# Row pitch of the weight stream in DRAM, and contiguous x quarters and half slots

## What was changed

All slots but the first two and the last move into a DRAM tensor whose rows lie 8704 bytes apart (8192 of data, 512 of zeros that no load reads). The halves of the first two slots and of the last slot become six tensors of 128 rows of 4096 bytes without gaps. The last slot's halves are also reordered, so that a partition's row of a half is one run of 4096 bytes in DRAM and in SBUF where it had been four runs of 1024; the matmuls read the new places. The quarters of x (128 rows of 4096 bytes, before at a pitch of 16384) lie without gaps.

```diff
--- before.py
+++ after.py
@@ -52,6 +52,7 @@
 JT = 4
 ROUNDS = D_FF // (JT * P)
 SLOT = 2048
+PITCH = SLOT + P
 
 MAGIC = 12582912.0
 PI = float(np.pi)
@@ -136,7 +137,7 @@
         self.wait()
 
 
-def build(nc, stream, xt_in, x_own, vecs, consts, picks, onehot, table, lam_in, dt_in, b_in, c_in, bglu_in, gatew_in, w2_in,
+def build(nc, stream, ends, xt_in, x_own, vecs, consts, picks, onehot, table, lam_in, dt_in, b_in, c_in, bglu_in, gatew_in, w2_in,
           ffn_gain, fin_gain, out):
     bias_copies = nc.dram_tensor("bias_copies", [OWN, HEADS, SPAN], F32, kind="Internal").ap()
 
@@ -393,7 +394,7 @@
                         sp.wait_ge(half_used, 2 * SPLIT.index(place("v", free[1])) + 2)
                     else:
                         slot_used(sp, free[1])
-                sp.dma_start(ring[b][:], stream[i]).then_inc(slot_in[b], 16)
+                sp.dma_start(ring[b][:], stream[i - 2, :, 0:SLOT]).then_inc(slot_in[b], 16)
 
             def load_b(n):
 
@@ -402,18 +403,18 @@
             sp.dma_start(vec[:], vecs[:, :]).then_inc(vec_in, 16)
 
             def load_x(n):
-                sp.dma_start(xt[:, 4 * n:4 * n + 4, :], xt_in[:, 4 * n:4 * n + 4, :]).then_inc(x_in[n], 16)
+                sp.dma_start(xt[:, 4 * n:4 * n + 4, :], xt_in[n]).then_inc(x_in[n], 16)
 
 
             half_slot = SLOT // 2
             load_x(0)
-            sp.dma_start(ring[0][:, 0:half_slot], stream[0, :, 0:half_slot]).then_inc(first_half_in[0], 16)
+            sp.dma_start(ring[0][:, 0:half_slot], ends[0]).then_inc(first_half_in[0], 16)
             load_x(1)
-            sp.dma_start(ring[0][:, half_slot:], stream[0, :, half_slot:]).then_inc(slot_in[0], 16)
+            sp.dma_start(ring[0][:, half_slot:], ends[1]).then_inc(slot_in[0], 16)
             load_x(2)
             load_x(3)
-            sp.dma_start(ring[1][:, 0:half_slot], stream[1, :, 0:half_slot]).then_inc(first_half_in[1], 16)
-            sp.dma_start(ring[1][:, half_slot:], stream[1, :, half_slot:]).then_inc(slot_in[1], 16)
+            sp.dma_start(ring[1][:, 0:half_slot], ends[2]).then_inc(first_half_in[1], 16)
+            sp.dma_start(ring[1][:, half_slot:], ends[3]).then_inc(slot_in[1], 16)
             sp.dma_start(cst[:], consts[:, :]).then_inc(cst_in, 16)
             for i in range(2, SLOTS - 1):
                 if i == place("u", 4):
@@ -458,9 +459,8 @@
             last_b, (_, before) = TAKES[SLOTS - 1]
             slot_used(sp, before)
             for n in range(2):
-                to, of = (t.rearrange("p (j h c) -> p j h c", j=JT, h=2)[:, :, n]
-                          for t in (ring[last_b][:], stream[SLOTS - 1]))
-                sp.dma_start(to, of).then_inc(slot_in[last_b] if n else last_half_in, 16)
+                sp.dma_start(ring[last_b][:, half_slot * n:half_slot * (n + 1)], ends[4 + n]
+                             ).then_inc(slot_in[last_b] if n else last_half_in, 16)
 
             for n in range(2):
                 c = slice(COLS // 2 * n, COLS // 2 * (n + 1))
@@ -1762,7 +1762,7 @@
                 c = slice(COLS // 2 * n, COLS // 2 * (n + 1))
                 for j in range(JT):
                     last = mm(ps[OWN * j:OWN * (j + 1), 7, c], ff_t[:, ROUNDS - 1, P - OWN:],
-                              slot(SLOTS - 1)[:, COLS * j + c.start:COLS * j + c.stop], start=False, stop=(n == 1))
+                              slot(SLOTS - 1)[:, COLS // 2 * (JT * n + j):COLS // 2 * (JT * n + j + 1)], start=False, stop=(n == 1))
             last.then_inc(whole_used, 1)
             row_sums(1)
 
@@ -1828,8 +1828,11 @@
     parts["ffn"] = gu.transpose(5, 1, 3, 2, 4, 0, 6).reshape(8 * ROUNDS, P, SLOT)
     parts["down"] = a["w_ffn_down"][0].reshape(JT, ROUNDS, P, SLOT).transpose(1, 0, 2, 3).reshape(JT * ROUNDS, P, SLOT)
     slots = np.stack([parts[kind][n] for kind, n in STREAM])
-    slots[0:2] = slots[0:2].reshape(2, P, 2, SLOT // 2).transpose(2, 1, 0, 3).reshape(2, P, SLOT)
-    return slots
+    first = slots[0:2].reshape(2, P, 2, SLOT // 2).transpose(2, 0, 1, 3).reshape(4, P, SLOT // 2)
+    last = slots[-1].reshape(P, JT, 2, COLS // 2).transpose(2, 0, 1, 3).reshape(2, P, SLOT // 2)
+    rows = np.zeros((SLOTS - 3, P, PITCH), np.float32)
+    rows[:, :, 0:SLOT] = slots[2:-1]
+    return rows, np.concatenate([first, last])
 
 
 def kernel(**inputs):
@@ -1856,7 +1859,8 @@
 
     gw = a["w_in"][0][:, 3584:].reshape(KT, P, NKV, R, 3)[..., [1, 2, 0]]
     gw = gw.transpose(1, 0, 3, 2, 4).reshape(P, KT, JT, 12)
-    shared = dict(stream=weight_stream(a), vecs=vecs, picks=group_picks(), onehot=bucket_rows(), table=a["rpb_table"], lam=lam,
+    rows, ends = weight_stream(a)
+    shared = dict(stream=rows, ends=ends, vecs=vecs, picks=group_picks(), onehot=bucket_rows(), table=a["rpb_table"], lam=lam,
                   dt=a["ssm_log_dt"][0].reshape(GROUPS, 1), b=b, c=c, bglu=bglu, gatew=gw,
                   w2=np.stack([a["cmp_w2_k"][0], a["cmp_w2_v"][0]], axis=1),
                   ffn_gain=a["ffn_norm"][0].reshape(JT, COLS), fin_gain=a["final_norm"].reshape(JT, COLS))
@@ -1866,11 +1870,11 @@
         end = OWN * (core + 1)
         seen = np.concatenate([np.zeros((SEQ - end, D), np.float32), x[:end]])
         own = x[end - OWN:end].reshape(OWN, JT, COLS).transpose(1, 0, 2).reshape(P, COLS)
-        maps.append(dict(shared, xt=np.ascontiguousarray(seen.reshape(SEQ, KT, P).transpose(2, 1, 0)),
+        maps.append(dict(shared, xt=np.ascontiguousarray(seen.reshape(SEQ, 4, KT // 4, P).transpose(1, 3, 2, 0)),
                          x_own=np.ascontiguousarray(own), consts=constants(core)))
 
     nc = _bacc.Bacc("TRN2", target_bir_lowering=False, num_devices=CORES)
-    order = ["stream", "xt", "x_own", "vecs", "consts", "picks", "onehot", "table", "lam", "dt", "b", "c", "bglu", "gatew", "w2",
+    order = ["stream", "ends", "xt", "x_own", "vecs", "consts", "picks", "onehot", "table", "lam", "dt", "b", "c", "bglu", "gatew", "w2",
              "ffn_gain", "fin_gain"]
     args = [nc.dram_tensor(n, maps[0][n].shape, F32, kind="ExternalInput").ap() for n in order]
     out = nc.dram_tensor("out", (P, COLS), F32, kind="ExternalOutput").ap()
```

## The program it belongs to

```python
h = rms_norm(x, attn_norm[l])
proj = h @ w_in[l]
u, q, kc, vc, ks_, vs_, kw, vw, gates = jnp.split(proj, IN_SPLITS, axis=-1)
y_ssm = s5_glu(u, ...)
y_nsa = nsa_mixer(q, kc, vc, ks_, vs_, kw, vw, gates, ...)
x = x + jnp.concatenate([y_ssm, y_nsa], axis=-1) @ w_out[l]
h = rms_norm(x, ffn_norm[l])
x = x + swiglu(h, w_ffn_gate[l], w_ffn_up[l], w_ffn_down[l])
...
return rms_norm(x, final_norm)

def swiglu(h, w_gate, w_up, w_down):     # D_FF = 5632
    return (jax.nn.silu(h @ w_gate) * (h @ w_up)) @ w_down
```

## Where the time went without the edit

| | us |
|---|---|
| time, median of 3 runs | 635.58 (635.07 to 637.26) |
| span of the profiled core (slowest of 8) | 631.6 |
| spans of the 8 cores | 624.1 to 631.6 |
| TensorE matmul busy | 450.7 (71%) |
| VectorE busy | 165.3 (26%) |
| ScalarE busy | 116.5 (18%) |
| GpSimd busy | 112.3 (18%) |

### Profiler output for the unedited kernel

The page is one execution under the profiler, slowest core; times in us unless marked ns, Lnnn a source line. Parts: engine busy times, 40 slices in busy tenths (PEclk is TensorE's granted clock), DMA queues, the critical chain, the costliest instruction groups (busy, mean ns, idle before and its releaser), DMA issues.

```text
span 631.6 us, 8766 instructions; the slowest of 8 cores (624.1 to 631.6 us)
## 1 busy us (share of the span) xinstructions
PE 450.7 (71%) x3824; PEld 233.7 (37%) x3824; DVE 165.3 (26%) x275; ACT 116.5 (18%) x205; POOL 112.3 (18%) x173
## 2 busy tenths in 40 slices
PE   2999989998796698656656655666656665566555
PEld 2999979797365353312211111222211100000000
DVE  3877759999471421000000000000000000000000
ACT  4836663353212332000000000000000100000000
POOL 4799986830011000000000000000000000000000
PEclk9999988899997798955575555555565655555566
DMA  8999939989999999999999999999999999999992
GB/s 226 348 328 328 331 129 290 340 298 316 321 298 350 346 345 342 338 326 348 343 348 341 341 327 332 345 347 341 330 342 341 342 344 344 336 335 343 340 341 106
DMA packets 31375, 203.04 MB, mean 321 GB/s; under 512 B 3665, under 2 KB 5649, under 8 KB 7912
## 3 DMA queue, kind: packets, MB, share of 16 engines
q1 hardware_dynamic: 30392, 201.29, 94.6%
q0 software_dynamic: 256, 0.56, 0.4%
q10 hardware_dynamic: 688, 0.62, 0.3%
HBM read 201.61 MB, written 0.85 MB: 321 GB/s over the span
## 4 chain that ended last, share of the span: by engine, by line
DMA 59%; PE 17%; POOL 8%; DVE 7%; issue 4%; ACT 3%; SPq 1%; DVEq 0%; POOLq 0%; ACTq 0%
DMA ring<-stream 59%; PE ps L1318 17%; POOL tmp L476 3%; POOL ang L476 2%; DVE low L966 2%; DVE part L966 1%; POOL w_t L476 1%; DVE bu L966 1%; ACT up L683 1%; PE ps L1321 1%; POOL rows_f L476 1%; POOL pow_in L476 1%; DVE bu L1250 1%; DVE agg L1092 1%; SPq L405 0%
## 5 line engine op out<-in xcount | busy, mean ns | idle before, releaser
L1318 PE MATMUL ps<-ring,h_t 128*32 128x256 f32 x1408 | 151.2, 580 | 90.1 <-DMA ring<-stream 88.7
L1318 PE MATMUL ps<-ring,ff_t 128*32 128x512 f32 (+1 forms) x360 | 82.1, 1005 | 52.0 <-DMA ring<-stream 52.0
L1318 PEld LDWEIGHTS ps<-ring,h_t 128*32 128x32 f32 x1408 | 51.0, 149 | 184.3 <-DMA ring<-stream 127.2
L1318 PE MATMUL ps<-h_parts,w_hi 128*128 128x256 f32 x512 | 71.6, 294 | 0.2 <-ACT w_hi L683 0.2
L1318 PEld LDWEIGHTS ps<-h_parts,w_hi 128*128 128x128 f32 x512 | 67.6, 201 | 3.8 <-ACT w_hi L683 1.6
L966 DVE TENSOR_TENSOR ff<-ps,sg 128x128 f32<-128x128 f32 x11 | 3.2, 292 | 242.5 <-ACT sg L954 242.5
L966 DVE TENSOR_TENSOR low<-ring,w_hi 128x1024 fp32r<-128x1024 f32 x39 | 54.3, 1397 | 8.6 <-ACT w_hi L683 7.9
L1318 PEld LDWEIGHTS ps<-ring,ff_t 128*32 128x32 f32 x360 | 9.3, 137 | 124.1 <-DMA ring<-stream 90.8
L683 ACT ACTIVATE w_hi<-ring 128x1024 fp32r<-128x1024 f32 x40 | 41.3, 1052 | 36.0 <-PE ps L1318 33.6
L954 ACT ACTIVATE sg<-ps 128x128 f32<-128x128 f32 x11 | 3.1, 278 | 238.8 <-PE ps L1318 238.8
L1318 PE MATMUL ps<-h_parts,low 128*128 128x256 f32 x256 | 37.1, 288 | 2.0 <-DVE low L966 2.0
(11 more groups left out here) (219 smaller groups left out, 384.1 us busy)
## 6 DMA issues: line engine op xcount, KB each, us to landing
ring<-stream SPq DMA_DIRECT2D x183, 1024.0 KB, 32.6
ring<-stream SPq DMA_DIRECT2D x6, 512.0 KB, 11.7
xt<-xt SPq DMA_DIRECT2D x4, 512.0 KB, 10.3
b_sb<-b SPq DMA_DIRECT2D x4, 512.0 KB, 8.8
bias_copies<-bias_sb ACTq DMA_DIRECT2D x1, 576.0 KB, 17.5
c_sb<-c SPq DMA_DIRECT2D x1, 512.0 KB, 14.2
bt<-bias_copies POOLq DMA_DIRECT2D x4, 128.0 KB, 9.4
gate_w<-gatew SPq DMA_DIRECT2D x1, 384.0 KB, 7.7
```

The lines of the kernel that those rows point to most:

```text
L1318: return nc.tensor.matmul(o, a, b, start=start, stop=stop)
```

## Expected

The prediction took the loads of the stream to bound the kernel; 2.6 us of rate, 2 us of skew and 1 us for the last halves made 5.6 us, giving 630 us, range 618 to 638 us.

## Timing with the edit

The edit hardly moved the run time (-0.49%).

The changed kernel takes 632.54 us (median of 5 runs, 631.17 to 633.47), the kernel before took 635.58 us beside it (5 runs, 634.97 to 637.26). The ratio is 0.9951, 95% interval 0.9932 to 0.9970: faster by 3.0 us.

The account below looks back on a forecast made before the run.

Parts of the forecast that it names:

- The main cause: End of the stream: a row pitch shifting addresses lets the engines finish evenly, taking 2 us of the 3 us of skew.
- Half a per cent of rate: DMA-bound stage of about 520 us: the pitch stops engines meeting in the same part of the memory, worth 2.6 us.
- The step's rival: Long stage: shared memory is full at 341 GB/s a core whatever the addresses; stays at 635.5 us, chance 0.28 within 0.3%.
- The last halves: Last slot's loads: runs growing from 1 KB to 4 KB gain 1 us.
- x and the first halves: Start of the kernel: the x quarters and first halves lie ahead of the stall and count for nothing.
- the stall for buffers: At 85 to 95 us the queue waits for free buffers, DMA share 0.40; gains before 85 us are mostly lost.

## Review

### Why the prediction was right in direction and place and wrong in three of its terms

The prediction was 630 us, a gain of 5.6 us, within 618 to 638 us; 632.54 us was measured, a gain of 3.0 us. The direction and the place were right, that of a stage of 520 us that waits for the loads of the stream. The size was nearly twice the measured one, and the range was so wide that it held the time before as well. The prediction had four terms, one of them set to nothing.

**The main cause: with rows that shift in address from slot to slot, the 16 DMA engines finish closer together. Right, and its size partly by luck.** The prediction took 2 us for this, from the tail in which some engines had run dry while the last wait went on. With the row pitch put in alone the kernel took 639.08 us against 640.8 us, by the ratio 0.30% less (interval 0.12 to 0.48%), which is 1.7 to 1.9 us. In the traces of the kernels before and after, the 16 engines' completions of the 200th load lie 9.6 and 7.1 us apart, and the last engine stands 6.1 and 4.0 us behind the mean one: 2.1 us, with the mean engine no earlier at all. The luck is in the share: the prediction took 2 of 3 us, but the trace of the kernel before holds 6 (an even finish at about 619.7 us and a last landing at 626.0 us on the slowest core before), of which the change took a third. The shift of the rows from slot to slot is enough for this gain, as the prediction guessed. With everything but the row pitch changed the kernel took 639.25 us; with 64 KB left free between slots and rows still back to back within a slot, the only difference, it took 637.60 us on the same chip, and the completions lay 7.3 us apart in place of 8.5. With 1 MB free between slots, which leaves every row of the tensor where it was modulo 1 MB, they lay 8.9 us apart, as without a gap. This last step, that it is the shift and not the mere gap, rests on one profiled execution of each kernel: the ratios to the kernel before, 0.9955 with 64 KB and 0.9971 with 1 MB, have intervals that overlap. Why a shift of addresses brings the engines together, no run here shows.

The Trainium skill, page "DMA: Bandwidth & Descriptors", section "Latency and other measured facts", tells of row pitches of 512 KiB and more at powers of two that slow copies, and advises to pad such a pitch by a few KiB or to lay tiles out contiguously. No run here has such a pitch. The tiles were contiguous with rows 8 KB apart, and a padding of 512 bytes a row still gained 0.30%, though not by rate.

**Half a per cent of rate, 2.6 us: wrong.** The step held that engines meeting in the same part of the memory cost rate, and that only a different rate moves the end. No rate came back, and the end moved all the same. The mean of the cores in 300 to 400 us was 340.5 GB/s before and 338.1 after, and on a second chip 336.2 GB/s with the pitch alone and 336.6 with everything but the pitch, each from one execution. In the traces before and after, the lower rate cost what the start had brought: the mean engine was 1.2 us ahead at the 50th load and level at the 200th. The pitch changed when the last engine finishes, and no gain in what is moved was seen. The step's rival, that the rate stays whatever the addresses are as the memory is full, was right that no rate came back and wrong for the time; that the memory is what limits the rate no run here shows. The Trainium skill, page "HBM Reference", section "Specifications (TRN2)", gives about 358 GB/s a core where both cores of a memory domain stream; all eight cores streamed here, and the traces have 333.9 to 340.9 GB/s in windows of the long stage, 5 to 7% under that, in every layout tried.

**The last halves, 1 us for runs of 4 KB in place of 1 KB: wrong.** With only the last slot's halves laid out anew the ratio was 1.0007 (0.9988 to 1.0027). A 1 KB packet took 46 ns and a 4 KB packet 159 ns in the median, so an engine with 16 rows of the two halves saves 16 x (4 x 46 - 159) ns = 0.4 us by that, less than this interval can show.

**x and the first halves count for nothing, since they lie ahead of the stall for buffers: partly wrong.** The stall is where TensorE is the slower one, and TensorE's own start came earlier. Its first matmul of the input projection came 0.7 us earlier after the change, the one at 89 us came 1.35 us earlier, and the 50th load completed 1.6 us earlier; a stage that waits for TensorE hands an earlier start on. In most cores that first matmul followed two others that waited for a small table load, issued beside those of x and the first slots, and this load landed 0.6 us earlier. Everything but the pitch gave 639.25 us against 640.8, 0.22% less (0.03 to 0.40%), and the same with 1 MB free between slots 0.29% less. The quarters of x alone gave 1.0000, the first two slots' halves alone 1.0006 and both together 0.9992 (0.9973 to 1.0012). On the chips of 640.8 us the matmul at 89 us began at 88.1 to 88.6 us in the kernels with x and the halves anew, and at 90.4 and 90.6 us in those with neither. With both together the mean of the eight cores' spans was 1.0 us shorter (standard error 0.25), though the slowest core's time does not show it beyond its noise. So an early start is shown, with a gain of 1 us in the mean core, and a gain of about 0.2% from everything but the pitch. How much of that the start holds in the slowest core, and what the rest is, stays open. In the run with both together the engines' spread was 11.6 us, larger than any lead from the start.

So the total of 5.6 us was nearly twice the 3.0 us measured: two terms of 3.6 us together were not there, and one that was set to nothing gave about 1.4 us. That the total came as near as it did is in part luck, as these errors offset each other.

### What to carry to other kernels

In a stage that waits for equal loads one after another, look at when the first and the last engine finish a load, not at the rate alone: here the last was 6.1 us behind the mean at equal rate, and a gap of 64 KB between 1 MB slots, or 512 bytes between rows, took about 1.5 to 2 us off. Pieces loaded ahead of a stall are not free if the stall is there because the compute engine is late; an earlier first operation went through to the end of that stage here, and must then still get past the drift of the engines. With effects of 0.2 to 0.3%, set the mean of the cores' spans beside the slowest, over all runs: it scatters less. A completion spread from one profiled execution is a hint that needs a second one.

### What was not expected of the hardware

The 16 completions of a load drift apart over a long stream, and in the stage without pauses they hardly come together again: in the kernel before 2.3 us at the 50th load, 5.4 us at the 140th, 9.6 us at the 200th and still 8.1 us at the last, and up to 11.6 us at the 200th in another layout. At the 20th load it had been 4.2 us; the stall for buffers lies between that and the 50th. The same kernel took 635.58 us on one chip, about 640.8 us on others and 631.76 us on another, more than any part of the change; its rate in 300 to 400 us was 340.5 GB/s on the first chip, while a kernel that differs from it only in the last slot had 337.2 GB/s on a chip of 640.8 us.
